# A hybrid encoder layer on eight cores: the second keys' load moved behind the third experts signal, and the early table's load behind the first half of x tile 0

**Trace summary.** The page is one execution under the profiler, slowest core; times in us unless marked ns, Lnnn a source line. Parts: engine busy times, 40 slices in busy tenths (PEclk is TensorE's granted clock), DMA queues, the critical chain, the costliest instruction groups (busy, mean ns, idle before and its releaser), DMA issues.

```text
span 293.4 us, 4853 instructions; the slowest of 8 cores (290.2 to 293.4 us)
## 1 busy us (share of the span) xinstructions
PE 173.4 (59%) x1957; PEld 110.3 (38%) x1957; DVE 173.3 (59%) x486; ACT 59.2 (20%) x160; POOL 90.5 (31%) x92
## 2 busy tenths in 40 slices
PE   7799999999712594746243826534212533244863
PEld 7686548685401253324121414222101321122651
DVE  3770101843495746987656886666598855644553
ACT  2341202740230321331000221040012100000002
POOL 3000300400165324125545206533321864617000
PEclk9999999999955586855755685755555555555575
DMA  6999999999989999999999999999999999999980
GB/s 156 326 343 323 324 374 299 325 331 343 304 235 290 341 342 340 345 345 342 338 351 333 344 328 280 350 329 341 332 333 345 336 334 345 329 342 328 326 290 20
DMA packets 12893, 93.04 MB, mean 317 GB/s; under 512 B 1604, under 2 KB 1860, under 8 KB 3784
## 3 DMA queue, kind: packets, MB, share of 16 engines
q0 software_dynamic: 9520, 67.11, 68.0%
q1 hardware_dynamic: 3128, 25.55, 26.8%
q10 hardware_dynamic: 224, 0.08, 0.1%
HBM read 92.47 MB, written 0.26 MB: 316 GB/s over the span
## 4 chain that ended last, share of the span: by engine, by line
DMA 45%; PE 27%; DVE 12%; issue 7%; ACT 3%; POOL 3%; SPq 1%; POOLq 0%; DVEq 0%; ACTq 0%
DMA w_place<-in_experts,expert 42%; PE psum L489 6%; PE psum L482 6%; PE psum L743 4%; POOL w_place L1373 3%; DMA w_place<-in_w_in 3%; DVE o_place L1248 3%; PE psum L683 3%; PE psum L624 2%; PE psum L534 2%; DVE diag L1258 1%; ACT active L911 1%; PE psum L511 1%; ACT o_place L825 1%; ACT x_place L836 1%
## 5 line engine op out<-in xcount | busy, mean ns | idle before, releaser
L743 PE MATMUL psum<-w_place,diag 128*32 128x128 f32 x1024 | 65.8, 406 | 105.7 <-DVE diag L1258 105.5
L1373 POOL DMA_INDIRECT w_place<-in_experts,expert x67 | 81.6, 1217 | 134.5 <-PE psum L743 100.0
L743 PEld LDWEIGHTS psum<-w_place,diag 128*32 128x32 f32 x1024 | 36.8, 154 | 133.1 <-DVE diag L1258 130.2
L1248 DVE SCALAR_TENSOR_TENSOR o_place<-w_place,o_place 128x1024 f32<-128x1024 f32 x32 | 39.2, 1225 | 25.0 <-DMA w_place<-in_experts,expert 24.9
L1248 DVE SCALAR_TENSOR_TENSOR o_place<-w_place,x 128x1024 f32<-128x1024 f32 x32 | 39.1, 1222 | 15.4 <-DMA w_place<-in_experts,expert 15.3
L911 ACT ACTIVATE active<-hidden 128x1 f32<-128x1 f32 x64 | 13.0, 202 | 139.6 <-DVE o_place L1248 139.5
L1258 DVE TENSOR_SCALAR diag<-same_token,active,gate 128x32 f32<-128x32 f32 x64 | 25.7, 402 | 20.9 <-ACT active L911 20.9
L482 PE MATMUL psum<-w_place,x_place 128*128 128x256 f32 (+1 forms) x80 | 20.4, 406 | 2.0 <-DMA w_place<-in_w_in 1.7
L489 PE MATMUL psum<-x_place,w_place 128*128 128x128 f32 (+2 forms) x80 | 18.0, 382 | 0.0
L482 PEld LDWEIGHTS psum<-w_place,x_place 128*128 128x128 f32 x80 | 14.7, 190 | 6.6 <-DMA w_place<-in_w_in 2.3
L489 PEld LDWEIGHTS psum<-x_place,w_place 128*128 128x128 f32 x80 | 11.4, 191 | 5.9 <-issue 3.9
(11 more groups left out here) (196 smaller groups left out, 194.2 us busy)
## 6 DMA issues: line engine op xcount, KB each, us to landing
q_place<-in_wq SPq DMA_DIRECT2D x4, 2048.0 KB, 20.2
o_place<-in_w_out SPq DMA_DIRECT2D x1, 4096.0 KB, 44.7
w_place<-in_w_in SPq DMA_DIRECT2D x1, 3072.0 KB, 22.6
w_place<-in_w_in SPq DMA_DIRECT2D x2, 1536.0 KB, 30.7
q_place<-in_x_rolled SPq DMA_DIRECT2D x3, 512.0 KB, 10.2
w_place<-in_experts,expert POOLq DMA_INDIRECT x67, 20.7
w_place<-in_w_in SPq DMA_DIRECT2D x2, 512.0 KB, 8.2
w_place<-in_w_in SPq DMA_DIRECT2D x1, 1024.0 KB, 13.2
```

What stands on the lines that cost most here:

```text
L743: last = nc.tensor.matmul(y_of[2 * s // STEPS][rows(r), i, :], diag[:, s % DIAGS, :], ring[:, s % RING, at:at + HALF_WIDE], start=False, s ...
L1248: nc.vector.scalar_tensor_tensor(out=products[:, s % 2, :], in0=ring[:, s % RING, 0:D], scalar=1.0, in1=x1_of[2 * s // STEPS], op0=ALU.mul ...
L1373: return nc.gpsimd.indirect_dma_start(out=out, out_offset=None, in_=experts, element_offset=first, in_offset=bass.IndirectOffsetOnAxis(ap= ...
```

**Old kernel.**

| what | value |
|---|---|
| median of 3 runs (lowest, highest) | 296.99 us (295.69, 297.59) |
| the profiled execution: its time, span of its slowest core | 295.13 us, 293.4 us |
| moved by DMA, mean rate | 93.04 MB, 317 GB/s |
| expert gathers, share of 16 DMA engines | 67.11 MB, 68.0% |
| chain that ended last: DMA, PE, DVE | 45%, 27%, 12% |
| the gathers' transfers in that chain | 42% |
| first gather issued, third gather issued | 79.53 us, 82.91 us |
| six experts after the second written (L1151) | 82.47 us |
| VectorE's first dot product | 88.55 us |
| first TensorE instruction on the second keys | 113.3 us |
| mean granted TensorE clock, cores | 0.687 to 0.695 |

**Reference program.**

```python
def peer_ffn(x, w_q, sub_keys, expert_u, expert_v):      # x: 512 tokens x 1024
    q = (xt @ w_q).reshape(n_tok, 8, 2, 128)
    sc = jnp.einsum('thzd,hznd->thzn', q, sub_keys)       # sub_keys: 8, 2, 128, 128
    top_v, top_i = lax.top_k(sc, 16)
    cand_s = top_v[:, :, 0, :, None] + top_v[:, :, 1, None, :]
    cand_i = top_i[:, :, 0, :, None] * 128 + top_i[:, :, 1, None, :]
    best_s, pos = lax.top_k(cand_s.reshape(n_tok, 8, 256), 16)
    e_idx = jnp.take_along_axis(cand_i, pos, axis=-1)     # 16 experts for each token and head
    gate = jax.nn.softmax(best_s, axis=-1)
    hidden = einsum('pd,pkd->pk', x, expert_u[e_idx])
    return einsum('pk,pkd->pd', gate * gelu(hidden), expert_v[e_idx])

def reference(x, ...):
    x = layer_norm(x, ln_in_g, ln_in_b)
    mix = hybrid_mixer(x, ...)
    x = layer_norm(ALPHA * x + mix, ln1_g, ln1_b)
    return layer_norm(ALPHA * x + peer_ffn(x, ...), ln2_g, ln2_b)
```

**Change tried.** The load of the second keys waited for the attention product `PVB`, which is the last reader of `v_b`, and stood ahead of the wait for `late_out_done`. It now stands behind `late_out_done`, and waits for `expert_ready` to be 3 as well. ScalarE's load of the `early` table, which waited for nothing, now waits until the first half of x tile 0 has landed (`x_left_loaded`).

```diff
@@ SyncE
             evacuated(sp, ("pool",))
             load_wq(3)
 
-            produced(sp, ("PVB",))
+            sp.wait_ge(late_out_done, 1)
+            sp.wait_ge(expert_ready, 3)
             load(keys_sb[1], keys[1], keys_loaded[1])
-
-            sp.wait_ge(late_out_done, 1)
             load(spread_ln2, rows_ln2_in, rows_ln2_loaded)
 
@@ ScalarE
             nc.scalar.activation(std[:, LN_2, 0:1], eps[:, :], ACT.Sqrt)
+            act.wait_ge(x_left_loaded, 16)
             act.dma_start(early[:, :], early_in).then_inc(early_loaded, 16)
             ln_std(LN_IN)
             act.wait_ge(early_loaded, 16)
```

**Effect.** Slower: a run takes 2.0% more time than it did.

The changed kernel takes 302.94 us (median of 4 runs, 302.2 to 303.1) beside 297.1 us for the kernel before (median of 4, 295.69 to 297.59). The ratio is 1.020, with a 95% interval of 1.016 to 1.024: 5.8 us slower. The profiled execution took 302.2 us, its slowest core (7) spans 300.5 us.

What follows compares the result with a forecast made beforehand. The prediction took TensorE and its chain of x tiles to bound the kernel ahead of the routing, the DMA engines behind it. It summed 297.0 + 1.0 (second keys) + 0.2 (early table) = 298.2 us, range 296.0 to 300.3.

Steps and rivals of the forecast that it cites:

- What bounds the kernel: Whole kernel: ahead of the routing TensorE and the chain of x tiles feeding it, behind it the DMA engines.
- The late early table: Start of the kernel: table lands at 8.5 to 9.5 us, delaying x tile 1 and TensorE; +0.2 us on average.
- the start of x tile 1: VectorE at the start: a table landing at 9.0 us moves tile 1 by some 0.4 us, and TensorE behind it.
- a gain of 0.2 us for x tile 0: Start of the kernel: x tile 0 may land 0.2 us earlier, hidden by the wait for weights at 8.80 us.
- The second keys: Hand-over to the gathers: moving their 512 KB load from in front of the gathers to beside them costs +1.0 us.
- the second half of it: Beside the gathers, from about 82.7 us: the keys find engines busy anyway and cost up to 1.6 us.
- The first half: Before the gathers: without the keys the queue runs dry earlier by 512 KB at some 330 GB/s, 1.6 us.
- small gaps: DMA engines at 83 to 90 us: small gaps take back a part of the keys' cost, leaving +1.0 us.
- No wait on the keys: Keys' first use at 113 us: they should land by 95 us, so no wait on them appears.
- The other side: Hand-over to the gathers: faster first gathers and keys filling gaps recover the whole 1.4 us idle time, giving 295.6 us.
- its second term: Start of the kernel: the +0.2 us counted in the sum for the early table issued later.

**Why the prediction was wrong.**

**What bounds the kernel: right.** TensorE and the x tiles bound the first 80 us, the DMA engines the rest. The stream of gathers ran at 334 to 336 GB/s on every core before and after, so any delay of the first gather goes straight to the end.

**The late early table, forecast at +0.2 us, cost 4.4 us: this step failed, and it is the main cause of the measured 5.8 us.** With this wait alone added, the kernel took 299.16 us beside 294.72 us (ratio 1.0163, 1.0143 to 1.0184). The mechanism was seen: a late table holds VectorE, VectorE starts x tile 1 late, and TensorE follows. Its size was not. The forecast had the table land at 8.5 to 9.5 us, that is 4 to 5 us behind its issue, because it had taken 4.1 us in the trace before. That 4.1 us belonged to a load issued at 0.93 us, when next to nothing moved yet (0.01 of the engines' time up to 2 us); 135 of its 144 packets were through by 4 us, beside SyncE's transfers. Issued at 3.4 us, behind five loads of SyncE (the rest of x tile 0, VB, which is the weights of the value product, in two halves, x tiles 1 and 2), it took 9.2 us and landed at 12.6 us: its queue moved no packet before 8 us, and then 4 us of small packets went out among large ones. VectorE reached x tile 1 at 13.85 instead of 10.09 us. TensorE's matmuls on x tile 1 started 5.2 us later on the mean of the cores, and the first gather was issued 5.5 us later. The forecast had said 0.4 us for the start of x tile 1, and a gain of 0.2 us for x tile 0, which did come 0.3 us earlier.

The Trainium skill, page "DMA: Bandwidth & Descriptors", section "Queues, rings and completion order", says that each DMA engine takes turns, packet by packet, between the queue rows that have work. The trace agrees from 8 us on, where ScalarE's 19, 62, 46 and 15 packets a microsecond go out beside SyncE's 71 to 84. From 3.4 to 8 us only SyncE's queue moved; the trace does not show whether ScalarE's packets were ready by then, and for the wait of such a load this measurement decides.

That the queue ahead of it is a cause was shown by holding SyncE's other loads back until the first half of x tile 0 had landed, in one run: on four cores the table then landed 4.3 to 4.5 us after its issue, close to the time before, and their first gathers came 4.4 us ahead of those of the other four cores (83.6 beside 87.9 us), where it still took 6.5 to 7.0 us. Why those four were slower stays open.

**Left out of the forecast: TensorE's clock.** TensorE idled for 5.2 us waiting for the table, the granted clock fell from 1.00 to 0.50 (1.2 GHz), and the first 12 matmuls on x tile 0 took 4.89 us, while 12 such matmuls take 2.86 us at the full clock. With TensorE kept busy in that wait by eighteen more matmuls, those on x tile 1 started 1.1 us earlier on the mean of the cores (18.6 beside 19.7 us), but the whole time was no shorter (300.28 beside 299.16 us), as a gap (1.7 us on core 6) appeared later on six of eight cores. On the two cores without it the first gather came 1.0 and 1.4 us earlier. So the clock's share at the start is measured, at about 1 us of the 4.4 us; that the whole kernel would be faster by as much is not shown. The Trainium skill, page "TensorE: Matmul & The Clock Gate", section "What's actually happening", says that an idle array falls back to 1.2 GHz; the trace agrees, with 0.50 granted behind the idle time.

**The second keys, forecast at +1.0 us, cost 1.5 us (0.9 to 2.1): right in kind and in size.** With their load alone moved, the kernel took 304.2 us beside 302.71 us (ratio 1.0050, 1.0031 to 1.0068). The forecast's reason was that the queue in front of the gathers runs dry 1.6 us earlier and the 512 KB return where the engines are full. The traces agree with the second half of it: the keys were issued at 87.73 us beside the gathers, and from the first gather to the end it took 214.3 and 214.4 us in the two traces with the keys moved, 211.5 to 212.6 us in five with the keys in their old place. The first half they do not show apart: the engines were nearly idle from 81 to 87 us, but so they were from 82 to 84 us with the table's wait alone. Whether small gaps took back a part, as forecast, the interval leaves open. No wait on the keys appeared, as forecast: they landed at 99.2 us and were first used at 120.1 us.

**The other side, 295.6 us by gathers that leave mixed queues faster, did not come.** From the first gather to the end it was 214.3 us on average over the cores, more than the 212.6 us of before.

**The sum** was 297.0 + 1.0 + 0.2 = 298.2 us, with 300.3 us as the upper bound; its second term was 4.2 us too small. With the two parts as they measured alone, 1.6% and 0.5% of 297.1 us, it is 297.1 + 4.8 + 1.5 = 303.4 us; the whole change took 302.94 us.

**What to carry to other kernels.**

The landing time that a trace shows for a load belongs to its place in the queues: the same 18 KB took 2.9 to 4.1 us in the old place and 7.9 to 9.6 us in the new one. A small table that the first tiles need should, by this case, be issued ahead of the burst of large loads: 18 KB whose issue went from 0.9 to 3.4 us, behind that burst, landed 7.9 us later on core 7, for an x tile that came 0.3 us earlier on the mean of the cores. Before delaying such a load, look at what is issued between its old and its new place, and at how long the engine behind it idles. Where the DMA engines bound the end, a load is better placed where they are idle: taken from in front of the gathers and put beside them, 512 KB cost 1.5 us, about their transfer time (1.6 us at 330 GB/s).

**What the runs showed of the hardware that was not expected.**

- A load on ScalarE's queue had no packet moved for over 4.6 us (core 7) while SyncE's queue had five loads ahead of it, though the engines' share was only 0.76 and 0.57 for two of these microseconds.
- With SyncE's later loads held back, the same 18 KB landed 4.3 to 4.5 us after their issue on four cores and 6.5 to 7.0 us on the other four, one of each kind in each of the pairs 0 and 1, 2 and 3, 4 and 5, 6 and 7.
- Eighteen more matmuls on TensorE at 8 us (36 matmul and 36 weight load instructions in the trace) came with an idle gap (1.7 us at 71.6 us on core 6) that no wait in the profile explains, on six of eight cores.
- On the first further chip TensorE's granted clock stood at 0.81 for long stretches of the part that it bounds (75 to 80 us, for one), in traces taken there, beside 1.00 from 20 to 80 us in the traces before and after the change. The kernel before took 302.71 us on that chip, beside 294.72 us on the second; that the clock makes the difference is not shown.
